# Two-block model on one core: other slots for a few steps of HGRN's second group, and VectorE in place of TensorE for turning v back in the delta rule

### What does this kernel compute?

```python
# gated delta rule, 24 value heads of width 128
qkv = silu(causal_conv(h[..., :CONV_CH], conv_w))          # width 6144; v is the last 3072 of it
a_mat = lower + eye                                        # unit lower triangular
u = triangular_solve(a_mat, v * beta)                      # v_beta: rows of v scaled by beta
w = triangular_solve(a_mat, k * beta * exp(g_cum))
...                                                        # scan over chunks with u, w, q, k

# HGRN, 8 heads of width 128
sig = sigmoid(f_pre)
f = lb + (1 - lb) * sig
k = (1 - lb) * (1 - sig)
o = chunk_scan(q, k, v, log(f))                            # decays are exp of differences of cumsum(log f)
```

### What does the change do?

In the delta rule, TensorE's `gdn_v_back` (two bursts of four 128 x 128 transposes per group, after slots 24 and 26) goes, and VectorE's `turn_v` writes the same two tiles `va2` and `vb2` in four portions, two beside level 3 and two beside level 4, each of 32 x 32 square transposes. ScalarE's scaled copies of these tiles to `n1` move from slots 27 and 29 to 31 and 32. In HGRN's second group (g = 1) ScalarE's sigmoids move from slot 5 to 4 and the logarithm from 7 to 6, and TensorE's turn of the query moves from slot 3 to 4; the first group keeps its slots.

```diff
@@ TensorE
-            def gdn_v_back(g, t):
-                pe.wait_ge(s["silu_done"], 3 * g + 3)
-                dst, done = take("gdn", ("va2", "vb2")[t], g)
-                for k in range(4):
-                    tr = pe.transpose(dst[:, k * P:(k + 1) * P], sq[:, k * SEQ + t * P:k * SEQ + (t + 1) * P], ident)
-                tr.then_inc(done, 1)
...
-                if q in (24, 26):
-                    gdn_v_back(g, (q - 24) // 2)
...
-                if q in (-1, 3):
-                    hgrn_turn(g, (q + 1) // 4)
+                if q == -1:
+                    hgrn_turn(g, 0)
+                if q == 3 + g:
+                    hgrn_turn(g, 1)
@@ ScalarE
-                if n in (27, 29):
-                    t = (n - 27) // 2
+                if n in (31, 32):
+                    t = n - 31
                     act.wait_ge(s["values_scaled"], g + 1)
                     b, done = full("gdn", ("va2", "vb2")[t], g)
...
-                if q == 3 + 2 * g:
+                if q == 3 + g:
                     for n, step in enumerate(("fa", "fb")):
...
-                if q == 5 + 2 * g:
+                if q == 5 + g:
                     for n, step in enumerate(("ga", "gb")):
@@ VectorE
+            def turn_v(g, i):
+
+                (a, na), (b, nb) = fill("gdn", "va2", g), fill("gdn", "vb2", g)
+                if i == 0:
+                    dve.wait_ge(s["silu_done"], 3 * g + 3)
+                    dve.wait_ge(emptied[a], na - 1)
+                    dve.wait_ge(emptied[b], nb - 1)
+
+                def square(j, tiles):
+                    return dve.transpose(squares(banks[a // 2], "t b")[32 * j:32 * (j + 1), :, tiles, 32 * i:32 * (i + 1)],
+                                         squares(sq, "b t")[32 * i:32 * (i + 1), :, tiles, 32 * j:32 * (j + 1)])
+                for j in range(4 if i < 3 else 3):
+                    square(j, slice(0, TT))
+                if i == 3:
+                    square(3, slice(0, 1)).then_inc(filled[a], 1)
+                    square(3, slice(1, 2)).then_inc(filled[b], 1)
...
                     gdn_level_p(g, n)
                     if n >= 4:
                         adds(n - 4)
+                    if n < 5:
+                        turn_v(g, 2 * n - 6)
                     gdn_level_n(g, n)
+                    if n < 5:
+                        turn_v(g, 2 * n - 5)
                 adds(3)
```

### What did one profiled run look like?

One profiled execution on the slowest core, in us unless ns is written; L12 is line 12 of the kernel. 1 busy time (PEld: TensorE's weight loads), 2 busy tenths in 40 slices (PEclk: granted clock), 3 DMA queues, 4 the chain that ended last, 5 costly groups with the idle time before them and its releaser, 6 DMA issues.

```text
span 2793.3 us, 38799 instructions
## 1 busy us (share of the span) xinstructions
PE 2750.5 (98%) x12767; PEld 2289.0 (82%) x12767; DVE 1252.4 (45%) x2621; ACT 1379.1 (49%) x1843; POOL 2339.7 (84%) x1831
## 2 busy tenths in 40 slices
PE   9999999999999899999999999999999999999998
PEld 7888888888888788888888887878878888888886
DVE  5232234224662555756746465545353323233234
ACT  4444444444444565655755545555445444444444
POOL 8988898888888676877867787878789999999997
PEclk9999999999999999999999999999999999999999
DMA  8555555555565444545445455544645555555553
GB/s 286 194 186 184 185 193 192 181 185 175 172 228 184 144 147 155 170 156 173 152 158 166 151 179 184 181 166 151 198 160 195 186 197 190 194 196 190 197 188 131
DMA packets 284353, 502.66 MB, mean 180 GB/s; under 512 B 18021, under 2 KB 68662, under 8 KB 283190
## 3 DMA queue, kind: packets, MB, share of 16 engines
q1 hardware_dynamic: 275606, 482.55, 52.6%
q10 hardware_dynamic: 8608, 18.24, 1.8%
HBM read 498.61 MB, written 2.12 MB: 179 GB/s over the span
## 4 chain that ended last, share of the span: by engine, by line
POOL 54%; PE 24%; issue 21%; POOLq 1%; DVE 0%; DVEq 0%; ACT 0%
POOL wlo L440 54%; PE acc L496 8%; PE acc L498 8%; PE acc L497 8%; POOLq L438 0%; POOLq L435 0%; DVE x_sb L2417 0%; POOLq L440 0%; DVE big L2393 0%; DVE kv L1865 0%; DVEq L165 0%; ACT small L1470 0%; DVE small L2384 0%; POOL eps_sb L434 0%; DVE small L2410 0%
## 5 line engine op out<-in xcount | busy, mean ns | idle before, releaser
L440 POOL TENSOR_TENSOR wlo<-raw,whi 128x512 fp32r<-128x512 f32 x1824 | 2339.2, 1316 | 436.5 <-ACT whi L1072 421.4
L1072 ACT ACTIVATE whi<-raw 128x1024 fp32r<-128x1024 f32 x910 | 958.4, 1060 | 1043.5 <-PE acc L498 998.1
L496 PE MATMUL acc<-whi,a_lo 128*128 128x512 f32 x2528 | 1000.4, 396 | 3.3 <-POOL wlo L440 2.4
L498 PE MATMUL acc<-whi,a_hi 128*128 128x512 f32 x2528 | 985.9, 390 | 0.0
L497 PE MATMUL acc<-wlo,a_hi 128*128 128x512 f32 x2528 | 985.4, 390 | 0.0
L496 PEld LDWEIGHTS acc<-whi,a_lo 128*128 128x128 f32 x2528 | 475.8, 188 | 103.7 <-POOL wlo L440 4.6
L498 PEld LDWEIGHTS acc<-whi,a_hi 128*128 128x128 f32 x2528 | 475.3, 188 | 99.9
L497 PEld LDWEIGHTS acc<-wlo,a_hi 128*128 128x128 f32 x2528 | 475.8, 188 | 97.1 <-issue 1.4
L496 PE MATMUL acc<-whi,b_lo 128*128 128x512 f32 x928 | 365.7, 394 | 0.0
L498 PE MATMUL acc<-whi,b_hi 128*128 128x512 f32 x928 | 361.4, 389 | 0.0
L497 PE MATMUL acc<-wlo,b_hi 128*128 128x512 f32 x928 | 361.2, 389 | 0.0
(11 more groups left out here) (307 smaller groups left out, 1969.0 us busy)
## 6 DMA issues: line engine op xcount, KB each, us to landing
raw<-in_w_in_ret SPq DMA_DIRECT2D x176, 512.0 KB, 4.4
raw<-in_w_in_gdn SPq DMA_DIRECT2D x176, 512.0 KB, 4.4
raw<-in_w_out SPq DMA_DIRECT2D x160, 512.0 KB, 4.5
raw<-in_w_mlp_in SPq DMA_DIRECT2D x128, 512.0 KB, 4.4
raw<-in_w_mlp_out SPq DMA_DIRECT2D x128, 512.0 KB, 4.5
raw<-in_w_in SPq DMA_DIRECT2D x80, 512.0 KB, 4.5
raw<-in_w_mem_kv SPq DMA_DIRECT2D x63, 512.0 KB, 4.8
cb<-log_decays ACTq DMA_DIRECT2D x6, 512.0 KB, 3.9
```

The lines of the kernel that those rows point to most:

```text
L440: part = pool.tensor_tensor(wlo[q % 4][:, c], raw_half[:, c], whi[q % 4][:, c].bitcast(f32), ALU.subtract)
L496: pe.matmul(dst, l, w_h, start=start and block == 0, stop=False)
L498: mm = pe.matmul(dst, h, w_h, start=False, stop=stop and block == KB - 1)
L1072: act.activation(whi[q % 4][:, :], raw[j][:, (q % 2) * HALF:(q % 2 + 1) * HALF], ACT.Copy).then_inc(hi_ready, 1)
```

### How long did it take before?

| what | before |
|---|---|
| median of the timed runs | 2792.7 us |
| profiled execution, its own time | 2795.12 us |
| span in its profile | 2793.3 us |
| TensorE busy (matmul) | 2750.5 us, 98% |
| GpSimd busy | 2339.7 us, 84% |
| ScalarE busy | 1379.1 us, 49% |
| VectorE busy | 1252.4 us, 45% |
| mean granted TensorE clock | 0.996 |

### Faster or slower?

The edit hardly moved the run time (-0.26%).

| | before | after |
|---|---|---|
| median, 10 runs each | 2793.15 us (2790.93 to 2795.43) | 2786.73 us (2784.05 to 2788.20) |
| profiled execution, its own time | 2795.12 us | 2784.07 us |
| span in its profile | 2793.3 us | 2782.3 us |
| TensorE busy | 2750.5 us, x12767 | 2741.3 us, x12719 |
| VectorE busy | 1252.4 us | 1300.7 us |

After over before is 0.9974, with a 95% interval of 0.9966 to 0.9982: 6.4 us less by the medians, clear of noise and inside the predicted range, but short of the 10.0 us of the sum.

What follows compares the result with a forecast made beforehand. TensorE was taken to bound both places, its matmul stream hardly pausing. The delta rule's 4.8 us and HGRN's 5.2 us summed to 10.0 us less, giving 2782.7 us, with a range of 2779 to 2789.5 us.

Steps and rivals of the forecast that it cites:

- HGRN: Second group: 3.26 us pause before the query's turn goes, 1.8 us from nine matmuls at lower clock, 0.1 us in turn: 5.2 us.
- the sum: Whole kernel: 4.8 us from the delta rule plus 5.2 us from HGRN make 10.0 us less, 2782.7 us.
- Delta rule, groups 1 to 5: Ten bursts of transposes leave TensorE between a level's second product and the next level's first, 0.48 us each: 4.8 us.
- no new pause: Delta rule: VectorE's four portions of about 1.7 us per group were counted as making TensorE wait nowhere anew.
- 0.4 us of play: Behind level 4's additions: the portion may end 0.2 us late, while TensorE, 0.48 us sooner, still leaves VectorE about 0.4 us.
- Delta rule, group 0: The burst lies inside a 1.79 us pause where TensorE awaits VectorE's level; removing it only lengthens that pause: no gain.
- The way to the other side: Portions overrun or wait for ScalarE; over 2 us stops before two levels, clock lost, about 6 us in five groups: 2812 us.

### Why was the prediction right in its direction and 3.6 us too far?

The main cause of the measured 6.4 us (ratio 0.9974, 0.9966 to 0.9982) is HGRN's second group: with its part of the change alone the kernel took 4.9 us less than before. With the delta rule's part alone it took 2.4 us less, which its interval (0.9986 to 1.0004) doesn't separate from nothing; the traces show that part's gain.

**HGRN: right in mechanism and size.** Forecast were 5.2 us: TensorE's 3.26 us of idle time before it turns the query, and the nine matmuls at the lower clock behind it. With this part alone the trace shows 5.3 us less from the keys' turn to the diagonal's products, no idle time before the query's turn, and a granted clock of 1.00 over the 30 us in which it was 0.94. What carries it is that TensorE comes a sub-block later: with the query's turn alone moved, 0.54 us of idle time were left and the same stretch was 4.3 us shorter; the sooner sigmoids gave the other 1.0 us. They let VectorE begin on the keys 1.8 us sooner, where some 2 us were forecast.

**Delta rule, groups 1 to 5: the step that failed.** A level here is two products of TensorE with a part of VectorE behind each, and each next product waits for that part. Forecast was 0.48 us for each of ten bursts of transposes taken from TensorE, 4.8 us, and no new pause. The price of a burst was right: behind level 3 the time from the second product to the next first one fell from 4.10 to 3.63 us. That VectorE's portions would fit without a new pause was not. The forecast had the portion ahead of VectorE's part of level 4's second product end 0.2 us late, within 0.4 us of play. Its own figures (a first part 0.4 us late, a portion of 1.7 us, 1.76 us of idle time) make 0.34 us, and a portion took 1.86 us, not 1.7 (VectorE's transposes of the same form take 0.455 us each in the kernel before, 1.82 us for four). In groups 1, 3 and 5 the portion behind level 3 set level 4's first part back by 0.37 us, inside the 0.4 us allowed; with the next portion the second part came 0.51 us late. TensorE came 0.17 us late by that, so the play was about 0.35 us. In groups 2 and 4 a stop of VectorE of 0.44 us, for which the profile shows no reason, came on top: 0.72 us late at the first part, 0.78 us at the second, and TensorE 0.43 us late.

So the step behind level 4 took 3.79 us in three groups and 4.06 us in two, instead of 3.63, and the products behind a late one took 0.08 us more. Groups 1 to 5 gained 2.7 us where 4.8 were forecast: of the 2.1 us missing, the portions make about 1.3 us and the two stops of VectorE about 0.7 us (both worked out from these steps). With the portion ahead of level 4's second part moved behind level 5's, all these steps were 3.62 to 3.64 us, in the groups with the stop of 0.44 us too, and the five groups gained 4.4 us. Each delay had been looked at by itself; VectorE's chain through two levels adds them.

**Delta rule, group 0: the second miss, 0.9 us.** The forecast said that the transposes there only fill a pause and that their removal changes nothing. The pause did grow by just the burst (1.79 to 2.23 us) and the products stayed 3.28 us apart. But behind the pause before level 5 TensorE's matmuls came 0.43 us apart instead of 0.23, its lower level of 1.2 GHz (granted clock 0.50), and the block of twelve cost 1.6 us more (5.30 instead of 3.72 us from product to product). In this trace the lower clock behind level 3's first product, ahead of all of this, was 0.7 us shorter than in that of before; among the five kernels that keep TensorE's transposes in this group it varies as much (5.38 to 6.06 us for the block), so that is luck. Group 0 took 33.63 us instead of 32.69. Whether the longer pause makes the clock fall is not settled: it fell behind it in two traces of three (the kernels of these two have the same program in this group), and behind the shorter pause in none of five.

With TensorE turning v in group 0 and the portions spread in the others, the kernel took 2784.19 us, 9.5 us less than before (interval 6.7 to 14.2 us), and its trace gained 10.2 us at the places of the change, where the sum had 10.0 us.

**The way to the other side** was portions that overrun in every group, with over 2 us of stop before each of two levels and the clock lost behind each. The overrun came, before one level and 0.2 to 0.4 us long, and no clock was lost in groups 1 to 5 (1.00 throughout).

**The traces against the medians.** The two profiled spans differ by 11.0 us, and 4.0 of them lie where nothing was changed: 1.2 us ahead of it, 2.8 us around the start of the MLP, where the clock was granted at 0.77 in one and 1.00 in the other. The runs of one and the same kernel differ by 4 us (2784.05 to 2788.20 us after, with mean clocks of 0.997 down to 0.995), and the one profiled after was among its shortest. The difference of the spans, though near the 10.0 us forecast, doesn't confirm it.

The Trainium skill, "VectorE: DVE Perf Modes", section "Rules for kernel authors", advises TensorE for a 128 x 128 transpose whose result may go to PSUM, and VectorE for one of 32 x 32. By cost the trace agrees: four 128 x 128 transposes cost TensorE 0.48 us, and VectorE 3.7 us in two portions of 32 x 32 squares. Here the dearer way is still the better one, since TensorE is the bound and VectorE had idle time.

### What carries over to other kernels?

Work moved from a bounding engine to one with idle time costs nothing only where it fits between two of that engine's deadlines: add up the second engine's whole chain from one release to the next, portions before it included, and put portions where the chain is shortest. Here a pause before a step was ended for the greater part by letting the waiting engine come one slot later (4.3 us), and only for the smaller by hurrying the one that it awaited (1.0 us); the first is worth trying first. And a gain of some microseconds should be followed through both traces by the starts of equal instructions; the difference of two spans mixes it with clock changes elsewhere.

### What did the runs show of the hardware that had not been expected?

VectorE's float32 subtractions of two operands in SBUF take from 0.7 to 1.8 us for the same 128 x 512. Before, GpSimd was idle from 1880.30 to 1885.47 (its two lines stand first), and VectorE's timeline reads:

```profile
1875.34 4.96 POOL L440 TENSOR_TENSOR wlo<-raw,whi 128x512 fp32r<-128x512 f32 x4 [1.78 <-ACT whi L1072]
1885.47 5.20 POOL L440 TENSOR_TENSOR wlo<-raw,whi 128x512 fp32r<-128x512 f32 x4 [5.17 <-ACT whi L1072]
...
1881.85 0.69 DVE L2467 TENSOR_TENSOR sq<-big 128x512 f32<-128x512 f32 x1
1882.45 0.68 DVE L2468 TENSOR_TENSOR sq<-big 128x512 f32<-128x512 f32 x1
1883.06 0.69 DVE L2467 TENSOR_TENSOR br<-big 128x512 f32<-128x512 f32 x1
1883.66 0.68 DVE L2468 TENSOR_TENSOR br<-big 128x512 f32<-128x512 f32 x1
```

After, TensorE no longer stops there, GpSimd works through, and the same four take 6.9 instead of 2.7 us:

```profile
1871.89 14.34 POOL L440 TENSOR_TENSOR wlo<-raw,whi 128x512 fp32r<-128x512 f32 x10
...
1877.14 1.59 DVE L2481 TENSOR_TENSOR sq<-big 128x512 f32<-128x512 f32 x1
1878.65 1.79 DVE L2482 TENSOR_TENSOR sq<-big 128x512 f32<-128x512 f32 x1
1880.36 1.77 DVE L2481 TENSOR_TENSOR br<-big 128x512 f32<-128x512 f32 x1
1882.06 1.76 DVE L2482 TENSOR_TENSOR br<-big 128x512 f32<-128x512 f32 x1
```

The Trainium skill, "SBUF — State Buffer", section "SBUF: two separate sides", says that VectorE with two operands in SBUF and a GpSimd instruction that reads SBUF take turns at a shared pair of ports, the whole instruction long; the trace agrees, with 0.69 us against 1.77. VectorE's transposes from SBUF to PSUM show nothing of it: 0.46 us at most for 32 x 256, with GpSimd busy beside them. It cost no time here: TensorE was busy all of 1860 to 1890 us.

One thing stays open. In groups 2 and 4 VectorE stood 0.44 us between two instructions of level 3, for no reason that the profile shows, and only in these groups was the step behind level 4 4.06 us long and not 3.79. The kernel before has two such stops too, of 0.38 and 0.39 us, but at small instructions ahead of the levels of groups 2 and 4 (at 1157.13 and 1373.23 us), where its steps show no delay. In each kernel in which VectorE turns v they are at a level's transpose instead, twice in the six groups. No run shows what they are.
